# Smallest expert group in 64 places, with native products on two column groups, and a new order of the experts

## The reference, cut to the part that the change touches

Two transformer blocks precede it. The last stage is a mixture of experts over 256 tokens of width 1024: 4 groups of 4 experts, each token goes to one group and to two experts in it.

## Time and profile before

| | |
|---|---|
| median of 3 runs | 1972.85 us (1966.98 to 1973.12) |
| profiled execution, its own time | 1968.14 us |
| its span | 1966.3 us |
| TensorE busy | 1892.5 us (96%) |
| VectorE busy | 1422.7 us (72%) |
| ScalarE busy | 1001.1 us (51%) |
| read from HBM | 380.32 MB, 194 GB/s over the span |

### The profile page before, as it was taken

How to read it: one execution, slowest core, us unless ns; L and a number is a source line. 1 busy time by engine, 2 the same in 40 slices (tenths; PEclk the granted TensorE clock), 3 DMA queues, 4 the chain that set the end, 5 groups by cost and what they waited for, 6 DMA issues and landing times.

```text
span 1966.3 us, 31675 instructions
## 1 busy us (share of the span) xinstructions
PE 1892.5 (96%) x12103; PEld 1648.7 (84%) x12103; DVE 1422.7 (72%) x2025; ACT 1001.1 (51%) x1523; POOL 0.2 (0%) x4
## 2 busy tenths in 40 slices
PE   5999999999999899999999999999999889999997
PEld 3777777776777799999999999998988878877776
DVE  5789999975756666677666666677766664579886
ACT  3325675743225554455445544455545364467775
POOL 0000000000000000000000000000000000000000
PEclk7999999999989999999999999999999999999999
DMA  9857987984401266665666465665644366679994
GB/s 327 236 172 238 307 265 233 297 266 130 112 22 44 75 177 180 189 195 174 183 187 177 123 195 170 174 186 152 170 131 139 93 235 182 182 261 362 329 340 184
DMA packets 516381, 383.08 MB, mean 195 GB/s; under 512 B 13825, under 2 KB 473994, under 8 KB 516130
## 3 DMA queue, kind: packets, MB, share of 16 engines
q1 hardware_dynamic: 515744, 381.12, 63.5%
q10 hardware_dynamic: 514, 0.30, 0.1%
HBM read 380.32 MB, written 1.05 MB: 194 GB/s over the span
## 4 chain that ended last, share of the span: by engine, by line
PE 88%; DVE 6%; ACT 2%; SPq 1%; issue 1%; DMA 1%; DVEq 0%; ACTq 0%
PE ps L2319 18%; PE ps L2321 17%; PE ps L2320 17%; PE ps L2987 4%; PE ps L2989 4%; PE ps L2988 4%; PE ps L2332 2%; PE ps L2333 2%; PE ps L2334 2%; PE ps L3005 2%; PE ps L3003 2%; PE ps L3004 2%; DVE lo L1423 1%; SPq L689 1%; ACT hi L913 1%
## 5 line engine op out<-in xcount | busy, mean ns | idle before, releaser
L2319 PE MATMUL ps<-nhi,hi 128*128 128x258 f32 (+2 forms) x1920 | 589.2, 307 | 0.0
L2321 PE MATMUL ps<-nhi,lo 128*128 128x258 f32 (+2 forms) x1920 | 586.3, 305 | 0.0
L2320 PE MATMUL ps<-nlo,hi 128*128 128x258 f32 (+2 forms) x1920 | 584.6, 304 | 0.0
L1423 DVE TENSOR_TENSOR lo<-raw,hi 128x1024 fp32r<-128x1024 f32 (+2 forms) x388 | 460.3, 1188 | 115.1 <-ACT hi L913 114.5
L913 ACT ACTIVATE hi<-raw 128x1024 fp32r<-128x1024 f32 (+2 forms) x388 | 395.3, 1024 | 247.3 <-PE ps L2321 191.4
L2319 PEld LDWEIGHTS ps<-nhi,hi 128*128 128x128 f32 x1920 | 363.3, 189 | 34.6 <-issue 16.0
L2321 PEld LDWEIGHTS ps<-nhi,lo 128*128 128x128 f32 x1920 | 362.2, 189 | 16.8
L2320 PEld LDWEIGHTS ps<-nlo,hi 128*128 128x128 f32 x1920 | 362.7, 189 | 16.1
L2319 PE MATMUL ps<-hhi,hi 128*128 128x256 f32 (+1 forms) x576 | 177.3, 308 | 0.0
L2320 PE MATMUL ps<-hlo,hi 128*128 128x256 f32 (+1 forms) x576 | 176.6, 307 | 0.0
L2321 PE MATMUL ps<-hhi,lo 128*128 128x256 f32 (+1 forms) x576 | 176.6, 307 | 0.0
(11 more groups left out here) (399 smaller groups left out, 3127.9 us busy)
## 6 DMA issues: line engine op xcount, KB each, us to landing
raw<-in_ffn_w_gu SPq DMA_DIRECT2D x176, 512.0 KB, 4.7
modw<-in_w_mod SPq DMA_DIRECT2D x56, 1024.0 KB, 7.3
raw<-in_ffn_w_d SPq DMA_DIRECT2D x64, 512.0 KB, 4.3
raw<-in_w_in SPq DMA_DIRECT2D x36, 512.0 KB, 4.0
raw<-in_w_exp_gate SPq DMA_DIRECT2D x36, 512.0 KB, 5.1
raw_more<-in_w_exp_up SPq DMA_DIRECT2D x36, 512.0 KB, 5.4
mod_early<-in_w_mod SPq DMA_DIRECT2D x16, 1024.0 KB, 10.4
raw<-in_w_exp_down SPq DMA_DIRECT2D x32, 512.0 KB, 5.5
```

Of the source, the lines that this page charges most:

```text
L1423: v.tensor_tensor(lo[:, s], raw[:, s], hi[:, s].bitcast(F32), ALU.subtract).then_inc(lo_ready, 1)
L2319: pe.matmul(bank(u, T), w_hi(u, k), h_, start=(k == 0), stop=False)
L2320: pe.matmul(bank(u, T), w_hi(u, k), l_, start=False, stop=False)
L2321: ins = pe.matmul(bank(u, T), w_lo(u, k), h_, start=False, stop=(k == nk - 1))
```

```diff
-            def expert_rows(w, s):
+            def rank_of(t, b):
+                return ((0, 3), (1, 2))[t // IN_GROUP][b]
+            def blocks_in(t, b):
+                return (((0, 1), (SMALL,)), ((2,), (3,)))[t // IN_GROUP][b]
...
+            def moe_slab(i, src):
-                if i >= RAWS:
-                    sp.wait_ge(moe_lo, i - RAWS + 1)
+                if i - RAWS in split_no:
+                    sp.wait_ge(moe_lo, split_no[i - RAWS] + 1)
+                elif i >= RAWS:
+                    sp.wait_ge(moe_used, i - RAWS + 1)
...
             def moe_split_lo(i):
-                dve.wait_ge(moe_hi, i + 1)
+                if i not in split_no:
+                    return
+                q = split_no[i]
+                dve.wait_ge(moe_hi, q + 1)
...
+            v.tensor_scalar(tn("cneg", 4), total, -1.0, None, ALU.mult)
             link(v.reduce_max(tn("cmax", 1), total, AX_X))
+            link(v.reduce_max(tn("cmin", 1), tn("cneg", 4), AX_X))
...
+            v.tensor_tensor(tn("low", 1), tn("most", 1), tn("fewest", 1), ALU.min)
+            link(v.tensor_tensor(tn("high", 1), tn("most", 1), tn("fewest", 1), ALU.max))
...
+            def up_small(t_, c):
+                i = up_index(t_, c, 1)
+                w = slab_whole(i)
+                if c == 4:
+                    pe.wait_ge(S["m_silu"], blocks_before(t_) + silu_order(t_).index(SMALL) + 1)
+                o = gate_of(SMALL) if c < 4 else up_of(SMALL)
+                for j in range(2):
+                    k = 2 * (c % 4) + j
+                    for q in range(2):
+                        at = j * 512 + q * SEQ
+                        ins = pe.matmul(o[q * HALF:(q + 1) * HALF], xg_small[:, k * HALF:(k + 1) * HALF], w[:, at:at + SEQ], start=(k == 0), stop=(k == KD - 1))
+                ins.then_inc(moe_used, 1)
...
+            def down_small(t_, c):
+                i = down_index(t_, c, 1)
+                w = slab_whole(i)
+                at = c % 2 * P + c // 2 * HALF
+                for n in range(2):
+                    ins = pe.matmul(bank(Y_BANK[SMALL])[n * HALF:(n + 1) * HALF], mh_of(0, t_, SMALL)[:, at:at + HALF], w[:, n * 512:(n + 1) * 512],
+                                    start=(c == 0), stop=(c == 3))
+                ins.then_inc(moe_used, 1)
...
+            for t_ in range(1, PAIRS):
+                for half in range(2):
+                    for b in range(2):
+                        if half == 0:
+                            pe.wait_ge(S["mh_hi_done"], blocks_before(t_) if b else blocks_before(t_ - 1) + 2)
+                            pe.wait_ge(S["mh_lo_done"], 2 * t_)
+                        for c in range(4 * half, 4 * half + 4):
+                            up(t_, c, b)
+                        if t_ == IN_GROUP + 1 and half != b:
+                            scatter_large(half)
...
+                for b in (1, 0):
+                    for c in range(DOWN_SLABS):
+                        down(t_ - 1, c, b)
+                        if b == c == 0:
+                            turn_hidden(t_, turned_with(t_, 1))
+                    if b:
+                        turn_hidden(t_, turned_with(t_, 0))
```

More of the change, by code:

```diff
@@ L64 @@
 DOWN_SLABS = 4
-STEP_SLABS = UP_SLABS + DOWN_SLABS
+PAIR_UP = 2 * UP_SLABS
+PAIR_DOWN = 2 * DOWN_SLABS
+PAIRS = N_EXPERTS // 2
+SMALL = 4
+HALF = P // 2
+XG_SLOTS = 4 * P
 HALF_BLOCKS = 4 * 4 * 2
@@ L184, in make_constants @@
         sel[e, e] = 1.0
-    rows = np.concatenate([np.arange(SLOTS), np.arange(4), 256 + P * np.arange(4), np.arange(3) , [0]])
+    iota = np.concatenate([np.arange(SLOTS - HALF), np.arange(SLOTS - P, SLOTS - HALF)])
+    rows = np.concatenate([iota, np.arange(4), 256 + P * np.arange(4), np.arange(1, 5)])
     return {
@@ L383, in build @@
         lg = A("lg", 2 * 20)
[L384 removed]
+        tiny = A("tiny", 192)
         wslot = A("wslot", 5 * 5)
@@ L467, in tn @@
             at, n = TINY[name]
-            assert n and at + n <= 160, name
+            assert n and at + n <= 192, name
             return tiny[:, at:at + n]
@@ L475, in slot_row @@
         def slot_row(name):
-            at, n = {"iota": (0, SLOTS), "four": (SLOTS, 4), "base": (SLOTS + 4, 4), "three": (SLOTS + 8, 3)}[name]
+            at, n = {"iota": (0, SLOTS), "four": (SLOTS, 4), "base": (SLOTS + 4, 4), "two": (SLOTS, 2), "last": (SLOTS + 8, 4)}[name]
             return slot_rows[:, at:at + n]
@@ new lines, in small, with blocks_before, silu_order, turned_with @@
+        def small(t, b):
+            return b == 1 and t < IN_GROUP
+        def rank_of(t, b):
+            return ((0, 3), (1, 2))[t // IN_GROUP][b]
+        def blocks_in(t, b):
+            return (((0, 1), (SMALL,)), ((2,), (3,)))[t // IN_GROUP][b]
+        def blocks_before(t):
+            return 3 * min(t, IN_GROUP) + 2 * max(t - IN_GROUP, 0)
+        def silu_order(t):
+            return (2, 3) if t >= IN_GROUP else (0, 1, SMALL)
+        def turned_with(t, b):
+            return blocks_in(t, b)[::-1]
@@ new lines, in turn_order @@
+        def turn_order(t):
+            return (2, 3) if t >= IN_GROUP else (1, 0, SMALL)
+        WHOLE = [up_index(t, c, 1) for t in range(IN_GROUP) for c in range(UP_SLABS)] + [down_index(t, c, 1) for t in range(IN_GROUP) for c in range(DOWN_SLABS)]
+        SPLIT = [i for i in range(N_EXPERTS * (UP_SLABS + DOWN_SLABS)) if i not in WHOLE]
+        split_no = {i: q for q, i in enumerate(SPLIT)}
+        GATE_BANK = {0: 0, 1: 1, 2: 0, 3: 1, SMALL: 3}
+        UP_BANK = {0: 2, 1: 0, 2: 2, 3: 3, SMALL: 3}
@@ new lines, in build, with side, gate_of, up_of @@
+        Y_BANK = {0: 4, 1: 6, 2: 4, 3: 6, SMALL: 1}
+        Y_ORDER = (0, 1, 3, 2)
+        def side(b):
+            return b % 2
+        def gate_of(b):
+            return bank(3, SEQ) if b == SMALL else bank(GATE_BANK[b])
+        def up_of(b):
+            return bank(3, SEQ, SEQ) if b == SMALL else bank(UP_BANK[b])
+        def turned_of(b):
+            return bank(3, SEQ) if b == SMALL else bank(UP_BANK[b])
+        def sg_of(b):
+            return sg_small[:, :] if b == SMALL else sg[:, side(b) * 512:(side(b) + 1) * 512]
@@ L521, in turned_pair, with hf_of, mh_of, y_sent @@
+        def hf_of(b):
+            return hf_small[:, :] if b == SMALL else hf[:, side(b) * 512:(side(b) + 1) * 512]
+        def mh_of(n, t, b):
+            if b == SMALL:
+                return mh_small[:, t % 2 * SEQ:(t % 2 + 1) * SEQ]
+            at = (t % 2 * 2 + side(b)) * 512
+            return (mh_hi, mh_lo)[n][:, at:at + 512]
+        def y_sent(b, n):
+            return 2 * Y_ORDER.index(b) + n + 1
         def turned_pair(q):
@@ L880, in moe_slab, with up_load @@
                 sp.dma_start(raw_slab(i), src).then_inc(slot_landed[i % RAWS], 16)
[L882 to L888, removed]
+            def up_load(t_, c, b):
+                w = expert_rows(t["w_exp_gate_2"] if c < 4 else t["w_exp_up_2"], t_, b)
+                moe_slab(up_index(t_, c, b), w[:, :, 2 * (c % 4):2 * (c % 4) + 2].rearrange("p a k n -> p (a k) n"))
@@ new lines, in down_load @@
+            def down_load(t_, c, b):
+                moe_slab(down_index(t_, c, b), expert_rows(t["w_exp_down_2"], t_, b)[:, :, c].rearrange("p a n -> p (a n)"))
+            for b in range(2):
+                for c in range(UP_SLABS):
+                    up_load(0, c, b)
+            for t_ in range(1, PAIRS):
+                for half in range(2):
+                    for b in range(2):
+                        for c in range(4 * half, 4 * half + 4):
+                            up_load(t_, c, b)
+                for b in (1, 0):
@@ L889, in _ @@
                     for c in range(DOWN_SLABS):
-                        moe_slab(up_at(s) + (UP_SLABS if s < N_EXPERTS else 0) + c, w[:, :, c].rearrange("p a n -> p (a n)"))
+                        down_load(t_ - 1, c, b)
+            for b in (1, 0):
+                for c in range(DOWN_SLABS):
+                    down_load(PAIRS - 1, c, b)
             for h in range(2):
@@ L1319, in gather_hi @@
                 act.wait_ge(S["g_ps"], (0 if first else KD) + k + 1)
[L1320 to L1323, removed]
+                at = k * XG_SLOTS + (0 if first else SLOTS_FIRST)
+                if not first:
+                    nc.scalar.activation(xg_small[:, k * HALF:(k + 1) * HALF], bank(4 + k % 4, HALF, SEQ), ACT.Copy, scale=col("norm_ffn", k))
+                nc.scalar.activation(xghi[:, at:at + SEQ], bank(k if first else 4 + k % 4, SEQ), ACT.Copy, scale=col("norm_ffn", k)).then_inc(S["g_hi"], 1)
             for k in range(KD):
@@ L1328, in _, with silu @@
             nc.scalar.activation(smat[:, :], ps[:, 0:5 * SEQ], ACT.Copy).then_inc(S["sm_done"], 1)
[L1330 to L1342, removed]
+            def silu(t_, blocks, used):
+                act.wait_ge(moe_used, used)
+                for b in blocks:
+                    if t_:
+                        act.wait_ge(S["m_hidden"], blocks_before(t_))
```

(251 more changed lines are left out.)

180 lines of the change are left out of this document (35 added, 145 removed).

## The result

The changed kernel takes 1946.12 us (median of 4 runs, 1942.41 to 1948.56) against 1969.91 us of the kernel before timed beside it (4 runs): a ratio of 0.9878, 95% interval 0.9849 to 0.9907, some 24 us faster. The profiled execution spans 1942.1 us, where the one of before spanned 1966.3.

What follows compares the result with a forecast made beforehand. TensorE was taken to bound the expert stage. From 1972.85 us, less 21.6 (native products), 1 (turns) and 3 (group boundaries), plus 2 (longer count), came 1949 us; the forecast was 1948, range 1936 to 1964 us.

Steps and rivals of the forecast that it cites:

- TensorE bounds the expert stage: Expert stage: TensorE busy throughout for large-group (34.5 us) and middle-group (17.3 us) experts, with slack in VectorE.
- Native products at 0.95 us a slab instead of 1.40: Smallest group's four experts: one native product per column group replaces three split ones, 48 slabs, 21.6 us saved.
- The turns: Smallest group's experts in the expert stage: fewer turns, 1 us saved on top of the slabs' 21.6 us.
- its 1.08 us a slab: Two pairs of 0.54 us, scaled from records filling 0.81 us, tile shape change included; 0.95 estimated without it.
- Loads do not bound a pair: Small experts alternating with large ones: 24 loads get some 45 us, where two middle experts take 35.
- a milder way to be slower: Unsplit slabs hold raw slots until TensorE reads them, large expert's loads come late: some 10 us of gain lost.
- Two of three group boundaries go: Between groups in the expert stage: two boundaries' waits vanish, about 1.5 us each, 3 us saved.
- A longer count of the tokens: Before places are known: about a dozen more small VectorE operations while TensorE waits, 2 us lost.
- The strongest way to be slower: Smallest group's slabs: column groups take turns, some 1.7 us a slab, about 1986 us; slower overall given 0.07.

## Why the prediction was right

The change was forecast to save 24.8 us, 1972.85 to 1948 us, and brought 24. **The main cause is that native fp32 products of 64 places run on the two halves of TensorE's columns at the same time.** With all of them on one half, their count, shapes and operands kept, the kernel took 1981.3 us, 35 us more than the changed kernel's 1946.1 and slower than the kernel before (ratio 1.0050, 1.0032 to 1.0068); a slab took 1.72 to 1.76 us instead of 0.86 to 0.90. With the products put back to split ones and the rest of the change kept, it took 1967.1 us, 0.9981 of the kernel before (0.9968 to 0.9994).

- *TensorE bounds the expert stage, so a shorter slab is worth its full difference.* Held. In the pair of a large and a small expert TensorE is busy for 45.50 of 45.50 us, and for 51.43 of 51.43 us with split products. VectorE and ScalarE lost 63 and 54 us of work, but with that work in place TensorE was just as full, so its going is no cause of its own. (The 34.5 us read for an expert of the largest group is the length of the stretch looked at; by the turns of two such experts it was 34.3.)
- *Native products at 0.95 us a slab instead of 1.40, 21.6 us.* Held, and a little small: 0.90 and 0.86 us, and 23.7 us by the pair times (four times 51.43 less 45.50). The turns, forecast at 1 us more, went from 80 to 72 at 0.11 us each: 0.9 us. The estimate came from an attention step that happened to use the same tile form and showed its columns overlapping; its 1.08 us a slab included the change of tile form, which the expert stage pays only a few times in a pair. The Trainium skill, "TensorEngine Tiling (Array Packing)", section "Key Properties", says that tiles operate independently; the trace agrees, at 0.11 us for a 256-column record with both groups and 0.22 us with one.
- *Loads do not bound a pair.* Held: 24 loads in 45.5 us are a DMA share of 0.75. The unsplit slabs do hold their raw buffers, but that reached TensorE once, as the gap of 2.8 us in the first pair, where the forecast named some 10 us as a milder way to be slower.
- *Two of three group boundaries go, 3 us.* The mechanism held, the size was half of what it is: with the new order and split products the stage was 6.3 us shorter than before, turns included, and TensorE's waits in it fell from 7.8 to 1.8 us. Each boundary held two waits, of 1.5 and 0.6 us, all three went, and with them the wait of 1.65 us behind the first expert's gather. The forecast counted one wait at each of two. This is read from the traces; no run puts the boundaries back alone.
- *A longer count of the tokens, 2 us.* The mechanism was sized well, at about 1.7 us of added VectorE operations between the count and the first gather. But the time from the count to the first expert product grew by 3.7 us. The other 2 us are clock: the five small products of the count ran at a granted clock of 0.50 where it was 1.00 before (1.0 us), and the first gather ran longer at the lower pace (1.0 us). The five small products had that pace in all five traces of the new order, against one trace of the kernel before; the cause stays open.
- *Not in the sum:* the first pair. There the small group's gate and up products follow each other with no large expert's work between them, so TensorE waited 2.8 us for a silu that stood on ScalarE behind a split, which waited for a load; then the granted clock was 0.53 for some 3.5 us. With the silu moved ahead, that stretch was 2.1 us shorter in one execution, 0.6 of it idle time and 1.5 of it clock. Whether the gap brought the low clock is open: behind a gap of 2.54 us at the same place, in the run with one column group for each slab, the clock stayed at 1.00.

The sizes that were off are +2.1 us on the native products, +2.3 on boundaries and turns together (6.3 against 4), -1.7 from the count to the first expert product and -2.8 in the first pair. They cancel, so that the total was closer than its parts, and that is luck. The strongest way to be slower, column groups that take turns at 1.7 us a slab and 1986 us in all, was priced well: with everything on one group a slab took 1.72 to 1.76 us and the kernel 1981 us.

## What to carry to other kernels

Where TensorE is the bound and a stationary operand fills half of its columns, give the other half its own part of the output and issue the two alternately; native fp32 then costs less than three rounded products, while without the second half it would cost more. Before pricing such a change, look in the trace for any step that already uses the tile form, and read start to start whether its records overlap. And when two streams are paired so that one covers the other's waits, look at the first pair, which has nothing to cover it.

## What the runs showed of the hardware

The two column groups do not only overlap when their products alternate. With one group for eight records and then the other for eight, the second group began while the first had three left, so that a later product started before earlier ones (a down product at 1714.56 us, the last up products of the slab before it at 1714.77 and 1715.20), and the whole kernel lost only 8 us to the cruder order, against 35 us on one group. A gap of 2.8 us in TensorE's work was followed by a granted clock of 0.53, near the 1.2 GHz level, and products at half pace. At the same place, a gap of 2.54 us in the run with one group for each slab was followed by 1.00, and so were gaps of 0.67 and 2.09 us with the silu moved ahead (1.00 from 1618 to 1628 us). A wait of 3.03 us, before the count of the tokens, was followed by 1.00 in the kernel before and by 0.50 in the changed one. So in these runs the length of the gap ahead of a stretch doesn't tell which clock it gets.
